# Stick-breaking attention: the low parts of slot Y move from Pool to VectorE, and Pool's second addition waits for another semaphore

**Trace summary.** One profiled execution on the slowest core, in us unless ns is written; L12 is line 12 of the kernel. 1 busy time (PEld: TensorE's weight loads), 2 busy tenths in 40 slices (PEclk: granted clock), 3 DMA queues, 4 the chain that ended last, 5 costly groups with the idle time before them and its releaser, 6 DMA issues.

```text
span 2129.7 us, 39956 instructions
## 1 busy us (share of the span) xinstructions
PE 2105.6 (99%) x16062; PEld 1995.7 (94%) x16078; DVE 1353.2 (64%) x2537; ACT 997.9 (47%) x1619; POOL 228.6 (11%) x162
## 2 busy tenths in 40 slices
PE   8999999999999999999999999999999999999998
PEld 7898998898999999999998989889989999999998
DVE  6669736776556773576465796377766377636753
ACT  5357414646526652344342672255465276424431
POOL 0012100000031110011300220000000401100112
PEclk9999999999999999999999999999999999999999
DMA  5231223121122222222332213221212222232222
GB/s 200 66 114 41 80 80 105 41 79 50 51 84 86 79 89 90 89 80 88 91 115 80 85 41 99 80 95 51 80 41 60 88 81 80 88 93 85 81 87 96
DMA packets 53493, 175.06 MB, mean 82 GB/s; under 512 B 6704, under 2 KB 11392, under 8 KB 53360
## 3 DMA queue, kind: packets, MB, share of 16 engines
q1 hardware_dynamic: 46896, 158.88, 24.3%
q0 software_dynamic: 2688, 9.95, 1.2%
q10 hardware_dynamic: 3776, 4.34, 0.6%
HBM read 160.25 MB, written 12.90 MB: 81 GB/s over the span
## 4 chain that ended last, share of the span: by engine, by line
PE 92%; DVE 4%; ACT 3%; POOL 1%; issue 0%; DMA 0%; ACTq 0%; SPq 0%; DVEq 0%
PE d L1391 61%; PE d L1441 12%; PE ab L1487 4%; PE d L1452 2%; PE ab L1717 2%; PE d L1769 2%; PE d L1760 2%; PE d L1491 1%; DVE w L853 1%; POOL r1l L410 1%; DVE hi L861 1%; PE ab L1747 1%; ACT w L608 1%; PE ab L1391 0%; PE ab L1538 0%
## 5 line engine op out<-in xcount | busy, mean ns | idle before, releaser
L468 ACT ACTIVATE wh<-raw 128x512 fp32r<-128x512 f32 x548 | 345.1, 631 | 723.2 <-PE d L1391 585.2
L814 DVE TENSOR_TENSOR wl<-raw,wh 128x512 fp32r<-128x512 f32 x548 | 388.2, 709 | 315.8 <-ACT wh L468 306.8
L1391 PE MATMUL d<-xh,wh 128*128 128x288 f32 x2400 | 514.7, 295 | 7.7 <-DVE wl L812 7.3
L1391 PE MATMUL d<-xl,wh 128*128 128x288 f32 x2400 | 511.9, 294 | 0.0
L1391 PE MATMUL d<-xh,wl 128*128 128x288 f32 x2400 | 511.6, 294 | 0.0
L1391 PEld LDWEIGHTS d<-xh,wh 128*128 128x128 f32 x2400 | 383.8, 189 | 11.5 <-issue 9.4
L1391 PEld LDWEIGHTS d<-xl,wh 128*128 128x128 f32 x2400 | 383.9, 189 | 0.0
L1391 PEld LDWEIGHTS d<-xh,wl 128*128 128x128 f32 x2400 | 383.7, 188 | 0.0
L1441 PE MATMUL d<-xh,wh 128*128 128x288 f32 x768 | 173.0, 306 | 0.5 <-DVE g L920 0.5
L1441 PE MATMUL d<-xl,wh 128*128 128x288 f32 x768 | 164.5, 295 | 0.0
L1441 PE MATMUL d<-xh,wl 128*128 128x288 f32 x768 | 164.5, 295 | 0.0
(11 more groups left out here) (315 smaller groups left out, 3291.5 us busy)
## 6 DMA issues: line engine op xcount, KB each, us to landing
raw<-in_w SPq DMA_DIRECT2D x288, 512.0 KB, 3.5
out_o_k<-k POOLq DMA_DIRECT2D x4, 1152.0 KB, 7.5
out_o_v<-v POOLq DMA_DIRECT2D x4, 1024.0 KB, 8.8
x<-in_xT SPq DMA_DIRECT2D x8, 288.0 KB, 6.2
out_y<-z SPq DMA_DIRECT2D x16, 144.0 KB, 1.9
k<-in_bc_k_past ACTq DMA_DIRECT2D x4, 512.0 KB, 5.1
v<-in_bc_v_past ACTq DMA_DIRECT2D x4, 512.0 KB, 6.1
w<-in_masks SPq DMA_DIRECT2D x1, 800.0 KB, 5.4
```

The source lines that it names most:

```text
L468: act.activation(wh[:, c % SPLIT_SLOTS, :], stored, ACT.Copy).then_inc(high_done, 1)
L814: dve.tensor_tensor(lows, stored, highs, ALU.subtract).then_inc(low_done, 1)
L1391: ins = pe.matmul(outs[half], w_, r_[:, kk, HALF * half:HALF * half + HALF], start=first and n == 0 and begin, stop=last and n == len(kks) ...
```

**Timings so far.**

- Time, median of 3 (us): 2131.57 (2131.51 to 2131.59)
- The profiled execution's own time (us): 2131.51
- Its span (us): 2129.7
- TensorE busy: 2105.6 us, 99% of the span
- VectorE busy: 1353.2 us, 64%
- ScalarE busy: 997.9 us, 47%
- Pool busy: 228.6 us, 11%
- L399, Pool, low parts of slot Y: x8, mean 2392 ns
- L405, Pool, first addition: x8, mean 937 ns
- L408, Pool, second addition: x8, mean 1631 ns; 1.29 us in the first pair of layer 0
- L861, VectorE, high parts of slot Z: x8, 627 / 1914 / 1917 ns (least, median, most)
- L863, VectorE, low parts of slot Z: x8, 1091 / 1516 / 1516 ns
- L853, VectorE, softplus of slot Z, second pair: 1.01 us in the chain of waits
- L859, VectorE, high parts of slot Y, second pair: 159.13 to 159.82

**Computes.**

```python
def sb_block(q_pos, q, k, v, k_pos):
    f32 = jnp.float32
    z = jnp.einsum('bqhd,bkhd->bhqk', q.astype(f32), k.astype(f32)) * HEAD_DIM ** -0.5
    strict = k_pos[None, :] < q_pos[:, None]
    la = jnp.where(strict, jax.nn.log_sigmoid(-z), 0.0)
    after = lax.cumsum(la, axis=3, reverse=True) - la
    a = jnp.where(strict, jnp.exp(jax.nn.log_sigmoid(z) + after), 0.0)
    return jnp.einsum('bhqk,bkhd->bqhd', a, v.astype(f32)).astype(q.dtype)
```

**Patch.** VectorE subtracts the high parts of slot Y itself, right after it has made them, and counts `sp_y_apart`. Pool's first addition and TensorE's `sums_y` wait for that count. Pool's second addition reads tile 2's columns and does not write them; it no longer waits for the low parts of slot Z (`sp_los`) but for `sp_z_ready`, which VectorE counts when the softplus of slot Z is in `w1`.

```diff
@@ gpsimd
                         for p in range(PAIRS):
-                            pool.wait_ge(sp_his, l * PAIRS + p + 1)
-                            pool.tensor_tensor(lo[:, 0:1024], w1[:, 0:1024], hi[:, 0:1024].bitcast(F32),
-                                               ALU.subtract).then_inc(sp_los_pool, 1)
 
                             b = l * PAIRS + p
                             sp = w1[:, 0:2048].rearrange("p (s i n) -> p s i n", s=2, i=2)
-                            pool.wait_ge(sp_los_pool, b + 1)
+                            pool.wait_ge(sp_y_apart, b + 1)
                             pool.tensor_tensor(sp[:, 0, :, 256:384], sp[:, 0, :, 256:384], sp[:, 0, :, 384:512], ALU.add).then_inc(r1_sums, 1)
-                            pool.wait_ge(sp_los, 2 * b + 1)
+                            pool.wait_ge(sp_z_ready, b + 1)
                             pool.wait_ge(r1_sums, 2 * b + 1)
                             pool.tensor_tensor(sp[:, 0, :, 128:384], sp[:, 0, :, 128:384], sp[:, 1, :, 0:256], ALU.add).then_inc(r1_sums, 1)
@@ vector, sums_of
                 plus(l, p, 0)
                 dve.tensor_copy(hi[:, 0:1024], w1[:, 0:1024]).then_inc(sp_his, 1)
+                dve.wait_ge(sp_his, l * PAIRS + p + 1)
+                dve.tensor_tensor(lo[:, 0:1024], w1[:, 0:1024], hi[:, 0:1024].bitcast(F32), ALU.subtract).then_inc(sp_y_apart, 1)
                 plus(l, p, 1)
+                dve.sem_inc(sp_z_ready, 1)
                 step(dve.tensor_copy(hi[:, 1024:1920], w1[:, 1024:1920]))
                 settle()
                 dve.tensor_tensor(lo[:, 1024:1920], w1[:, 1024:1920], hi[:, 1024:1920].bitcast(F32), ALU.subtract).then_inc(sp_los, 1)
@@ tensor
-                            pe.wait_ge(sp_los_pool, b + 1)
+                            pe.wait_ge(sp_y_apart, b + 1)
                             pe.wait_ge(sp_los, 2 * b + 1)
                             sums_y()
```

More of the change, by code:

```diff
@@ L245, in encoder @@
         dots, relus, idx_added, chosen_ready = map(sem, ("dots", "relus", "idx_added", "chosen_ready"))
-        zs, soft, sp_his, sp_los, sp_los_pool, late, sufs, atts = map(sem, (
-            "zs", "soft", "sp_his", "sp_los", "sp_los_pool", "late", "sufs", "atts"))
+        zs, soft, sp_his, sp_los, sp_y_apart, late, sufs, atts = map(sem, (
+            "zs", "soft", "sp_his", "sp_los", "sp_y_apart", "late", "sufs", "atts"))
         r1_sums, r1_highs, r1_lows = sem("r1_sums"), sem("r1_highs"), sem("r1_lows")
+        sp_z_ready = sem("sp_z_ready")
         sample_apart, sp_hxs = sem("sample_apart"), sem("sp_hxs")
```

**Effect.** Change in run time: +0.21%.

The changed kernel took 2135.80 us (median of 14 runs, 2134.49 to 2138.17) against 2131.58 us for the kernel before (14 runs, 2130.54 to 2132.14): ratio 1.0021, 95% interval 1.0013 to 1.0028. That is 4.2 us slower. The profiled execution took 2135.64 us; its span is 2133.7 us, 4.0 us longer than that of the kernel before.

What follows compares the result with a forecast made beforehand. It took TensorE, running almost without a gap, as the bound, with the end of `sums_of` deciding. 2131.6 + 6 x 0.65 = 2135.5 us; it predicted 2135.3 us, 8 times in 10 within 2131.0 to 2138.6.

Steps and rivals of the forecast that it cites:

- What TensorE could win back at most, 2.0 us: TensorE's stalls ahead of `later_x` in the six steady head pairs, 2.0 us in all, are the most the change could return.
- The chain behind slot Z's low parts: From slot Z's low parts a gapless chain through `g`, ScalarE and `r1h` reaches `r1l`, which ends 0.65 us later.
- VectorE and Pool exclude each other: On reads of the same memory: slot Z's copy took 1.92 us beside Pool, 0.63 without; its low parts 1.52, 1.09 without.
- Where Pool's addition falls: In the second pair, Pool's second addition slips between slot Z's copy and the subtraction: 1.2 us, to 164.0.
- the predicted order: Second pair: softplus Z ends at 162.1, copy Z at 162.8, Pool's second addition at 164.0, slot Z's low parts at 165.0.
- The size per pair: In each of six steady pairs, `r1l` ends and `later_x` begins 0.65 us later.
- The stall ahead of `sums_y`: TensorE asks for slot Z's low parts at 164.55, gets them at 165.0 and stalls for 0.4 us.
- The first pair has slack enough.: The first pair of heads has slack enough; the sum counts 0.65 us for six pairs only.
- a predicted sum of 3.9: Over the whole kernel, 6 x 0.65 = 3.9 us are added to 2131.6 us.

**Why the prediction came out right, and where its steps missed.**

**The cause of the loss.** Pool's second addition, released as soon as slot Z's softplus was done, starts together with VectorE's copy of slot Z into `hi` and holds it off for about its own length of 1.29 us: the copy takes 1.77 us in place of 0.63. Each of the six steady pairs of heads (pairs 2 to 4 of both layers) takes 0.80 us longer. With the old wait put back and the subtraction left on VectorE, the kernel took 2130.1 us (2135.8 for the change, 2131.6 before); with the addition cut to a sixteenth of its columns and released just as early, 2130.1 us too; with only the early release, and the subtraction still on Pool, 2140.1 us. So the half of the change that looked like pure freedom costs, and the half that looked like added work does not.

**What TensorE could win back at most, 2.0 us.** The prediction took TensorE's stalls ahead of `later_x` (the product over what the later tiles contribute) in the six steady pairs as the most that could be won. No median went further: the two best variants were 1.4 us below the kernel before. But the bound left the first pair of each layer out, and there the changed kernel did gain, 0.28 and 0.20 us.

**The chain behind slot Z's low parts.** The prediction said that `later_x` hangs on a chain behind the low parts (VectorE's gate subtraction, ScalarE's gate and `r1h`, Pool's `r1l`) and moves with their end. It did: low parts 0.80 us later, `later_x` 0.80 us later. Therefore the earlier addition brought nothing: after it, Pool stood idle for 4.33 us until `r1h` was there.

**VectorE and Pool exclude each other.** Right for the copy and the subtractions. In the changed kernel Pool's addition ran from 161.60 to 162.89 at its undisturbed 1.29 us, and the copy, begun at 161.61, ended at 163.38. The Trainium skill, page "SBUF — State Buffer", section "SBUF: two separate sides", calls the port pair that VectorE and Pool share an exclusive lock, taken for the whole instruction by whichever of the two starts first, with the other fully blocked; on VectorE's side this holds for instructions in a two-port mode or, against a Pool instruction that reads SBUF, with two inputs in SBUF. The traces agree: Pool's recorded start lies 0.01 us ahead, the smallest step that these times have, and Pool went first; with the count put on the softplus instruction the copy was 0.04 us ahead, and it went first.

**Where Pool's addition falls: this step failed.** The prediction let it slip in between the copy and the low parts. It came at the same instant as the copy and won. The price is near to it (1.14 us more on the copy, where the prediction put the addition's 1.2 us between the two), because whichever instruction is hit, the low parts end later by it. VectorE's separate count of the finished softplus, which the prediction had left out, added 0.11 us between the softplus and the copy and so let Pool be first. With the softplus instruction itself counting, the predicted order appeared: the copy kept its 0.63 us and the low parts took 2.06 us in place of 1.09. That kernel took 2134.6 us in its one run, and its steady pairs grew by 0.54 us.

**The size per pair.** Predicted 0.65 us, measured 0.80. For the order that it had drawn, the prediction was 0.11 us too high (0.54 measured); the separate count and the other order that came with it cost 0.27 us more (27.31 for 27.04 us a pair). The stall ahead of `sums_y`, the first products that need slot Z's low parts, was put at 0.4 us; these products started 0.72 us later than before, of which 0.15 us lies between the end of the low parts (7.25 us after softplus Y) and the start of the products (7.40), which the prediction did not count.

**"The first pair has slack enough."** Missed on the good side: the first pairs gained 0.28 us in layer 0 and 0.20 in layer 1. In layer 0, Pool, spared the subtraction, was done with `r1l` sooner, and VectorE's copy of slot X, which `r1l` held off and TensorE waited for, ended 0.42 us sooner, counted from softplus Y. With the subtraction left on Pool and only the early release, the first pairs gained nothing (0.13 and 0.19 us longer). The two errors offset each other in part: 4.8 - 0.48 = 4.3 us (4.2 between the medians) against a predicted sum of 3.9. So it is in part luck that the predicted time (2135.3 us for a measured 2135.8) is as near as it is; and it was put 0.2 us below the 2135.5 of its own sum, without a reason given.

**What to carry to other kernels.**

Before a wait is loosened, ask two things: does anybody use the result earlier, and on what will the instruction now fall? Here `r1h` stood in ScalarE's order behind a chain of VectorE, so an earlier Pool addition was worth nothing, and it landed on VectorE's critical copy (0.63 to 1.77 us). Between two engines that exclude each other, work that nobody waits for is best tied behind the critical instructions of the other engine, even by a wait that the data does not ask for; here that wait was worth 5.7 us (2130.1 for 2135.8).

Moving work from Pool to VectorE need not lengthen VectorE's chain: the subtraction of 1.23 us came to VectorE, the 1.7 us for which Pool had held off slot Z's copy and low parts (1.92 for 0.63 us and 1.52 for 1.09) went, and with the old wait the stretch from softplus Y to the end of slot Z's low parts fell from 6.45 to 6.00 us. The kernel then took 2130.1 us for 2131.6 before, a gain that its interval (ratio 0.9983 to 1.0003) does not secure.

**What the runs showed of the hardware that was not expected.**

- A Pool instruction that is waiting gets in between two VectorE instructions that follow each other within 0.03 us: with the softplus instruction itself counting, the copy ran from 162.02 to 162.65 and the low parts were issued at 162.68, but it was Pool that ran, and the low parts took 2.06 us.
- Not every VectorE instruction is held off. VectorE's softplus of slot Z, which reads one of its operands from PSUM, took 1.08 us in the changed kernel's second pair with Pool's first addition beside it (0.74 us, from 160.54), and 1.08 us in the first pair too, where Pool did nothing at that time.
- The held instruction ends sooner behind Pool than its full length: the copy 0.49 us after Pool's end (0.63 us alone), the low parts 0.95 us after it (1.09 alone).
- In the run with the early release alone, the granted clock of TensorE was 0.50 (1.2 GHz) from 171.7 to 175.0, right behind a stall of 1.43 us; this pair took 1.54 us longer than the other steady ones, so that the clock cost as much again as the stall. The stalls of the same length in the five later pairs of that trace left the clock at 1.00. What told them apart, the runs do not show.
